# A hybrid mixer block on 8 cores: VectorE one unit behind in the feed-forward, up weights by GpSimd, and waits of TensorE for its own matmuls

**Trace summary.** How to read it: one execution, slowest core, us unless ns; L and a number is a source line. 1 busy time by engine, 2 the same in 40 slices (tenths; PEclk the granted TensorE clock), 3 DMA queues, 4 the chain that set the end, 5 groups by cost and what they waited for, 6 DMA issues and landing times. The chain is left out here.

```text
span 937.4 us, 17983 instructions; the slowest of 8 cores (925.3 to 937.4 us)
## 1 busy us (share of the span) xinstructions
PE 813.8 (87%) x5676; PEld 760.3 (81%) x5676; DVE 629.5 (67%) x981; ACT 492.9 (53%) x904; POOL 278.2 (30%) x376
## 2 busy tenths in 40 slices
PE   2797879999999999999787889788966999997993
PEld 0796769798989897979677779677956999997993
DVE  3873347778787878787876385846477877875443
ACT  4673146575757575748468354534445555553330
POOL 0120035263636363636423000600063344330002
PEclk9987989999999999999789989779977888887997
DMA  6660020102010101011203364322322444454531
GB/s 185 212 181 29 12 69 1 46 1 69 1 46 2 46 2 46 2 46 69 64 6 136 89 205 144 104 68 69 113 89 81 169 163 175 159 183 147 163 93 45
DMA packets 32538, 82.74 MB, mean 88 GB/s; under 512 B 3504, under 2 KB 16560, under 8 KB 32448
## 3 DMA queue, kind: packets, MB, share of 16 engines
q1 hardware_dynamic: 32256, 81.07, 26.9%
q0 software_dynamic: 192, 0.53, 0.1%
HBM read 79.49 MB, written 2.11 MB: 87 GB/s over the span
## 5 line engine op out<-in xcount | busy, mean ns | idle before, releaser
L167 PE MATMUL PS<-blk_h_hi,all_res_whi 128*128 128x258 f32 x480 | 149.4, 311 | 25.6 <-DVE blk_h_lo L1357 13.0
L168 PE MATMUL PS<-blk_h_lo,all_res_whi 128*128 128x258 f32 x480 | 146.2, 305 | 0.0
L169 PE MATMUL PS<-blk_h_hi,all_res_wlo 128*128 128x258 f32 x480 | 145.9, 304 | 0.0
L140 ACT ACTIVATE all_res_whi<-all_res_raw 128x1024 fp32r<-128x1024 f32 (+1 forms) x100 | 109.9, 1101 | 35.6 <-PE PS L169 33.4
L167 PEld LDWEIGHTS PS<-blk_h_hi,all_res_whi 128*128 128x128 f32 x480 | 104.1, 217 | 28.3 <-issue 28.0
L1090 DVE TENSOR_TENSOR_SCAN sb_stick<-sb_leave,sb_start 128x514 f32<-128x514 f32 (+1 forms) x71 | 93.0, 1310 | 21.9 <-ACT sb_leave L997 17.1
L168 PEld LDWEIGHTS PS<-blk_h_lo,all_res_whi 128*128 128x128 f32 x480 | 104.6, 218 | 0.2
L169 PEld LDWEIGHTS PS<-blk_h_hi,all_res_wlo 128*128 128x128 f32 x480 | 104.2, 217 | 0.0
L902 POOL COPY sb_left<-sb_stick 128x2 f32<-128x2 f32 (+1 forms) x71 | 17.6, 248 | 210.7 <-DVE sb_stick L1090 210.7
L167 PE MATMUL PS<-all_h_h,all_res_kw_hi 128*128 128x256 f32 x256 | 75.7, 296 | 1.2 <-ACT sb_u L948 1.2
L154 POOL TENSOR_TENSOR all_res_wlo<-all_res_raw,all_res_whi 128x1024 fp32r<-128x1024 f32 x20 | 50.5, 2526 | 80.9 <-ACT all_res_whi L140 80.9
(11 more groups left out here) (335 smaller groups left out, 2564.3 us busy)
## 6 DMA issues: line engine op xcount, KB each, us to landing
all_res_raw<-w_up SPq DMA_DIRECT2D x44, 512.0 KB, 3.7
all_res_raw<-w_down SPq DMA_DIRECT2D x16, 704.0 KB, 4.5
all_res_raw<-w_kv SPq DMA_DIRECT2D x16, 512.0 KB, 3.7
all_x_x<-xT SPq DMA_DIRECT2D x7, 1024.0 KB, 5.4
all_res_raw<-w_out SPq DMA_DIRECT2D x8, 512.0 KB, 4.3
all_res_raw<-w_q SPq DMA_DIRECT2D x8, 512.0 KB, 4.0
all_res_raw<-w_o SPq DMA_DIRECT2D x8, 512.0 KB, 3.3
own_x<-xT SPq DMA_DIRECT2D x8, 192.0 KB, 7.0
```

What stands on the lines that cost most here:

```text
L140: self.nc.scalar.activation(hi, self.raw[u % self.RAW][:, 0:n], ACT.Copy).then_inc(self.hi_ready, 1)
L167: nc.tensor.matmul(out, wh, xh, start=start, stop=False)
L168: nc.tensor.matmul(out, wh, xl, start=False, stop=False)
L169: return nc.tensor.matmul(out, wl, xh, start=False, stop=stop)
```

**Timings so far.**

| | us |
|---|---|
| median of 3 runs (lowest to highest) | 938.1 (937.71 to 940.17) |
| the profiled execution | 938.98 |
| its span, slowest core (core 1) | 937.4 |
| PE, DVE, ACT, POOL busy on that core | 813.8, 629.5, 492.9, 278.2 |

**Task.**

```python
D_MODEL, SEQ, D_FF, FFN_CONV, XA_HEADS = 1024, 2048, 2816, 3, 4
def conv_gated_ffn(h, w_up, conv_w, conv_b, w_down):
    z = causal_dwconv(h @ w_up, conv_w, conv_b)
    g, up = jnp.split(z, 2, axis=-1)
    return (jax.nn.gelu(g) * up) @ w_down

x = x + rmsnorm(hybrid_mixer(rmsnorm(x, norm_mix_pre), ...), norm_mix_post)
x = x + rmsnorm(memory_cross_attention(rmsnorm(x, norm_xa_pre), rmsnorm(mem, norm_mem), ...), norm_xa_post)
x = x + rmsnorm(conv_gated_ffn(rmsnorm(x, norm_ffn_pre), w_up, conv_w, conv_b, w_down), norm_ffn_post)
```

**Patch.**

`Join`: all eight tiles are joined on DVE (`join`), with one weight unit's subtraction after the fourth; POOL only sums squares in pairs, and later restores (`restore`); the reciprocal (`invert`) is called later, between other steps. `first_two` becomes `first_three`: a third unit, two tiles at a time, from the fifth tile on, and the second averaging right after it. Cross-attention: query(3) has another PSUM bank, the factor is turned ahead of score(0), casts and subtractions of weights are put between the steps one by one, and ACT touches a function early (`table`) so that its table is loaded there. Feed-forward: z is gone; `even` works in place in PSUM, `base` and `taps` read PSUM, the up half's last tap and the gate write PSUM banks 4 and 7 (`gate_bank`); DVE works on taps one unit behind `even`; all up weights from the fifth unit on are subtracted by POOL; ACT's casts run further ahead; the first two down units are subtracted by DVE in its last two up steps; POOL restores after the last up unit. TensorE waits for `used` of all its earlier units ahead of up units 3, 7, ... 43 and ahead of each pair of down units, and takes an up bank again when the taps of the unit six before are done.

```diff
-    ON_POOL = (2, 4, 7)
...
+    def join(self, dve, k):
+        self.nc.vector.tensor_tensor(self.x[:, k], self.x[:, k], self.root_of, ALU.mult).then_inc(self.stretched, 1)
+        dve.wait_ge(self.stretched, k + 1)
+        self.nc.vector.tensor_tensor(self.y[:, k], self.x[:, k], self.y[:, k], ALU.add).then_inc(self.joined, 1)
...
-    def on_vector(self, dve):
+    def on_vector(self, dve, W, upto):
         dve.wait_ge(self.rooted, 1)
         dve.wait_ge(self.copied, KD)
...
+        for k in range(KD + 1):
+            if k < KD:
+                self.join(dve, k)
+            if k >= 1:
+                self.rest(dve, k - 1)
+            if k == 3:
+                W.lo(dve, upto)
+    def invert(self, dve):
         self.nc.vector.reciprocal(self.inverse, self.root_of).then_inc(self.inverted, 1)
     def on_pool(self, pool):
...
+        pool.wait_ge(self.h_lo, KD)
         for k in range(0, KD, 2):
             pool.wait_ge(self.again, k + 2)
             self.nc.gpsimd.tensor_tensor(self.sq[:, k], self.sq[:, k], self.sq[:, k + 1], ALU.add).then_inc(self.paired, 1)
+        pool.wait_ge(self.rooted, 1)
+        self.nc.gpsimd.tensor_tensor(self.square_of, self.root_of, self.root_of, ALU.mult).then_inc(self.root_squared, 1)
+    def restore(self, pool):
         pool.wait_ge(self.inverted, 1)
-        pool.wait_ge(self.joined[0], len(self.mine[0]))
+        pool.wait_ge(self.joined, KD)
         for k in range(KD):
             self.nc.gpsimd.tensor_tensor(self.x[:, k], self.y[:, k], self.inverse, ALU.mult).then_inc(self.restored, 1)
...
-            return PS[:, 5 if n == 2 else n % 2, 0:T]
+            return PS[:, {2: 5, 3: 4}.get(n, n % 2), 0:T]
...
+        def gate_bank(i):
+            return PS[:, (4, 7)[i % 2], 0:OWN]
...
+                def table(function):
+                    nc.scalar.activation(first[:, :], C["eps"][:, :], function)
...
+                W.hi(act, QUERY + 3)
...
+                W.hi(act, QUERY + 4)
                 query(0)
                 query(1)
+                J1.factor_root(act)
                 query(2)
-                J1.factor_root(act)
+                W.hi(act, QUERY + 6)
+                table(ACT.Exp)
                 query(3)
+                W.hi(act, QUERY + 7)
+                exponent(0)
                 query(4)
-                exponent(0)
+                W.hi(act, QUERY + 8)
+                p_cast(0)
                 query(5)
-                p_cast(0)
+                W.hi(act, BACK + 1)
...
+                table(ACT.Sqrt)
...
+                W.hi(act, UP + 3)
...
+                def base(u):
+                    i, half = u // 2, u % 2
+                    act.wait_ge(zed, u + 1)
+                    if i >= 2:
+                        act.wait_ge(u_taps, HALO * (i - 1)) if half else act.wait_ge(gated, i - 1)
+                    nc.scalar.activation(c[:, i % 2, half], up_bank(u)[:, HALO:], ACT.Identity,
+                                         scale=column(C, "ffn_cw", HALO * 2 * FT + half * FT + i),
+                                         bias=column(C, "ffn_cb", half * FT + i)).then_inc(based, 1)
+                W.hi(act, UP + 5)
                 J2.factor_root(act)
-                for i in range(FT):
-                    for half in range(2):
-                        u = 2 * i + half
-                        W.hi(act, UP + u + 3)
-                        act.wait_ge(zed, u + 1)
+                W.hi(act, UP + 6)
+                table(ACT.Gelu_apprx_tanh)
+                for u in range(U):
+                    i, half = u // 2, u % 2
+                    if not half:
                         if i >= 2:
-                            act.wait_ge(gated if half == 0 else a_lo, i - 1)
-                        nc.scalar.activation(c[:, i % 2, half], z[:, i % 2, half, HALO:], ACT.Identity,
-                                             scale=column(C, "ffn_cw", HALO * 2 * FT + half * FT + i),
-                                             bias=column(C, "ffn_cb", half * FT + i)).then_inc(based, 1)
+                            cast(i - 2)
                         if i >= 1:
-                            (cast if half else gelu)(i - 1)
+                            gelu(i - 1)
+                    base(u)
+                    W.hi(act, UP + u + 5)
+                cast(FT - 2)
                 gelu(FT - 1)
+                table(ACT.Sqrt)
                 cast(FT - 1)
...
+                J1.invert(dve)
...
                 def even(u):
+                    dve.wait_ge(W.used, UP + u + 1)
+                    nc.vector.tensor_tensor(up_bank(u), up_bank(u), J2.factor, ALU.mult).then_inc(zed, 1)
+                def taps(u):
                     i, half = u // 2, u % 2
-                    dve.wait_ge(W.used, UP + u + 1)
-                    nc.vector.tensor_tensor(z[:, i % 2, half], up_bank(u), J2.factor, ALU.mult).then_inc(zed, 1)
-                def taps(i, half):
                     done = u_taps if half else g_taps
-                    dve.wait_ge(based, 2 * i + half + 1)
+                    dve.wait_ge(based, u + 1)
                     for j in range(HALO):
                         if j:
                             dve.wait_ge(done, HALO * i + j)
-                        nc.vector.scalar_tensor_tensor(out=c[:, i % 2, half], in0=z[:, i % 2, half, j:j + OWN],
+                        to = gate_bank(i) if half and j == HALO - 1 else c[:, i % 2, half]
+                        nc.vector.scalar_tensor_tensor(out=to, in0=up_bank(u)[:, j:j + OWN],
                                                        scalar=column(C, "ffn_cw", j * 2 * FT + half * FT + i),
                                                        in1=c[:, i % 2, half], op0=ALU.mult, op1=ALU.add).then_inc(done, 1)
                 def gate(i):
                     dve.wait_ge(gelud, i + 1)
                     dve.wait_ge(u_taps, HALO * (i + 1))
-                    nc.vector.tensor_tensor(c[:, i % 2, 1], c[:, i % 2, 1], c[:, i % 2, 0], ALU.mult).then_inc(gated, 1)
+                    nc.vector.tensor_tensor(gate_bank(i), gate_bank(i), c[:, i % 2, 0], ALU.mult).then_inc(gated, 1)
                 def rest(i):
                     dve.wait_ge(a_hi, i + 1)
-                    nc.vector.tensor_tensor(al[:, i], c[:, i % 2, 1], f32(ah[:, i]), ALU.subtract).then_inc(a_lo, 1)
-                W.lo(dve, ON_VECTOR)
+                    nc.vector.tensor_tensor(al[:, i], gate_bank(i), f32(ah[:, i]), ALU.subtract).then_inc(a_lo, 1)
+                W.lo(dve, UP + 4)
...
-                for i in range(FT):
-                    even(2 * i)
-                    taps(i, 0)
-                    if i >= 1:
+                for u in range(U):
+                    i, half = u // 2, u % 2
+                    even(u)
+                    if u >= 1:
+                        taps(u - 1)
+                    if half and i >= 1:
                         gate(i - 1)
-                    even(2 * i + 1)
-                    low(2 * i + 3)
-                    taps(i, 1)
-                    if i >= 1:
-                        rest(i - 1)
+                    if not half and i >= 2:
+                        rest(i - 2)
+                    if u == U - 9:
+                        J2.invert(dve)
+                    if u >= U - 2:
+                        W.one(dve, nc.vector, UP + u + 2)
+                taps(U - 1)
+                rest(FT - 2)
                 gate(FT - 1)
                 rest(FT - 1)
                 for n in range(KD):
-                    for u in range(2 * n + (2 if n else 0), min(2 * n + 4, 2 * KD)):
+                    for u in range(2 * n + 2, min(2 * n + 4, 2 * KD)):
                         W.one(dve, nc.vector, DOWN + u)
+                    dve.wait_ge(J2.restored, n + 1)
                     dve.wait_ge(squared, n + 1)
...
                 H.on_pool(pool)
-                pool.wait_ge(x_in, 16)
                 J1.on_pool(pool)
+                pool.wait_ge(scaled, TN * XH)
+                J1.restore(pool)
                 J2.on_pool(pool)
-                for u in range(ON_VECTOR, DOWN, 2):
+                for u in range(UP + 4, DOWN):
                     W.one(pool, nc.gpsimd, u)
+                J2.restore(pool)
...
-                def first_two(J, bank, freed):
+                def first_three(J, bank, freed, again):
...
+                    def tile(u, k):
+                        wh, wl = units[u]
+                        last = products(nc, bank(u), wh[:, k], wl[:, k], hi[:, k], lo[:, k], k == 0, k == KD - 1)
+                        if k == KD - 1:
+                            last.then_inc(W.used, 1)
                     for k in range(KD):
                         pe.wait_ge(J.h_lo, k + 1)
-                        for u, (wh, wl) in enumerate(units):
-                            last = products(nc, bank(u), wh[:, k], wl[:, k], hi[:, k], lo[:, k], k == 0, k == KD - 1)
-                            if k == KD - 1:
-                                last.then_inc(W.used, 1)
```

(50 more changed lines are left out.)

62 lines of the change are left out of this document (19 added, 43 removed).

**Outcome.** The kernel now needs 2.8% less time.

The changed kernel takes 912.0 us (median of 4 runs, 910.5 to 913.25) against 937.9 before: a ratio of 0.972, 95% interval 0.9696 to 0.9744. Measured once more (x9) it took 913.8 us, ratio 0.9711 (0.9674 to 0.9748). Single executions of most versions run parts of the span at a granted clock of 0.81 on some cores; the comparisons leave out those that are longer by it, and of four runs in which most executions were so (x5 to x8, medians 956.3, 927.0, 928.9 and 920.6 us) only stages of the profile are read.

What follows compares the result with a forecast made beforehand. TensorE at clock 0.81 was taken to bound die 0, waits for weights die 1. Core 1 at clock 1.00 summed to 904.4 us, plus 3.0 and 5.7 for slow stretches and 0.7 around the span: 914 us, range 904 to 927.

Steps and rivals of the forecast that it cites:

- Cross-attention, -9.1: First join to second root: join -2.3, turn's idle -4.0, slow matmuls -2.0, reciprocal +0.5, table load -1.3 us.
- Start of the up stage, -8.5: TensorE's 7.82 us wait for unit 4 shrinks, gaining 6.5 us, and the slow matmuls behind it give 2.0.
- Rate of the up stage, -8.5 on die 1: Up loop: with PSUM operands DVE and GpSimd no longer hold each other; core 6 gains its 8.5 us of idle.
- Added waits, +5.2 and +3.1: TensorE's waits for its own matmuls cost 0.53 us each: ten in the up stage, six in the down stage.
- Up to down, -4.5: Between the stages: 5.99 us idle and 2.0 of slow matmuls go, 3.5 us of waits left; bounds -8 and -1.
- End, -1.3: Ahead of the last root: the Sqrt table load of 1.28 us is moved away.
- Die 0's clock, s = 0.41: Up stage, die 0: a share of 0.41 runs at clock 0.81, costing 5.7 us.
- rival 2: The pauses keep die 0 at clock 1.00 and core 6 sets the time: 912 us; chance 0.15.
- Rival 1: Die 0's clock stays down for nine tenths of the up stage: 921 us; chance 0.25.
- rival 4: Early gains fail: the third units and the turn's idle give nothing (10.6 us): 924 us; chance 0.08.
- Rival 3: TensorE's added wait never holds, so no 8.3 us cost but no pause either: 912 us; chance 0.05.
- Rival 5: Pauses drop the clock to 1.2 GHz behind the added waits in both stages; a third gives 959 us; chance 0.05.

Runs made afterwards that it cites:

- x9: The changed kernel, unchanged, measured again beside three variants on one chip: 913.8 us, ratio 0.9711.
- x5: The kernel before, unchanged, profiled once more: median 956.3 us, most executions partly at clock 0.81.
- x8: The changed kernel with every second up unit from the eighth on subtracted by DVE again, GpSimd the others: median 920.6 us, most executions partly at clock 0.81.
- x11: The changed kernel with the third unit behind the first two again in both joins, instead of in their pauses: 914.5 us, ratio 0.972.
- x3: The changed kernel with the scaled units written to SBUF as before, bases and taps reading them there: 935.3 us, ratio 0.9948.
- x1: The changed kernel without its nineteen added waits of TensorE: 908.9 us, ratio 0.9689.
- x7: The changed kernel with casts of the seventh and eighth up unit early and no added waits: median 928.9 us, most executions partly at clock 0.81.
- x10: The changed kernel with casts of the seventh and eighth up unit early and no added waits, on another chip: 903.7 us, ratio 0.9587.
- x12: The changed kernel without its four small activations that load ScalarE's tables early: 915.7 us, ratio 0.9742.

**Why the prediction came out.**

912.0 against a forecast of 914, inside 904 to 927. Faster was right, and for most of the reasons given, but three terms were mis-sized and the step that was called the deciding one failed. That the total came within 2 us is in part luck. By its parts:

- **Cross-attention, -9.1.** On core 4 the two joins' roots end at 584.3 and 678.5 us before and at 590.9 and 676.3 after: 94.2 to 85.4, -8.8 (-10.1 on the mean of die 1). The turn's idle went as said, the table load too. Of the joins the size was right (third unit 15.8 us after the root, forecast 16.1), the reason only in part: the matmuls put into the pauses are worth little (x11), and by the rows the rest comes from DVE without GpSimd beside it and from the third unit's weights being ready.
- **Start of the up stage, -8.5: mis-sized.** "I work out 1.3 us left" was 3.3, and the slow matmuls behind it stayed: on core 4 at 0.50 for 5.6 us. Core 6 had the same 3.3 us and kept 1.00, its stage 126.8 us instead of 129.4. The sum left out that DVE's small product of the halo has two SBUF operands and stood 1.80 us behind GpSimd, though the earlier trace rows show two such operations standing. Instead of 8.5 the step gave 4.5 on most cores.
- **Rate of the up stage, -8.5 on die 1: right in its reason, mis-sized.** The waits for GpSimd are gone from the loop, and DVE's operations take what the earlier trace rows let expect. x3 shows the reason, x8 that GpSimd's larger share isn't part of it. But the window 723.00:849.00 of the earlier trace rows reaches past core 6's last up matmul, which ended at 846.7: 2.3 of the 8.5 us lie behind it and are counted again in the step from up to down. And a wait for GpSimd, like an added one, costs more than its idle: on core 6 the steps around the waits in the loop were 10.8 us longer in all than steps of 0.12, where the idle was 6.2. The two errors go against each other.
- **Added waits, +5.2 and +3.1.** The up stage's is right: 5.2 us (x1). The down stage's is **mis-sized**: 0. There an averaging stands between the last matmul of a unit and the wait, so the matmul is done by then; the prediction saw this for the first wait of the up stage and overlooked it here.
- **Up to down, -4.5.** The idle of 5.99 us became 0.96; from the last up to the last down matmul core 6 went from 73.8 us (846.7 to 920.5) to 70.5 (820.2 to 890.7), -3.3, where forecast were -4.5 + 3.1 = -1.4. On the mean of die 1 it was -2.4.
- **End, -1.3.** Right (x12).
- **Die 0's clock, s = 0.41: failed.** It was 0 in the up stage, and not by the pauses, as rival 2 had it, since x1, x7 and x10 have none. The 0.81 of the earlier trace rows belongs to single executions: x5 shows it on two cores and not on their neighbours. In the up stage it cost the kernel before under 2 us (140.9 against 139.0), since at 1.00 it waits for weights. The choice drew a mean out of one execution's stretches.

Three of the misses nearly cancel: 914 - 2.3 (clock) - 3.1 (down waits) + 4.0 (start) = 912.6. The time of the slowest core also holds the part ahead of the joins. From the end of the first join's root to its own end a core of die 1 gained 24.8 to 31.9 us, 27.1 on the mean, where 25.9 were forecast for core 6; one of die 0 gained 32.4 on the mean, where 33.0 were forecast without 0.81. Core 4, which now ends last, reached that root 6.6 us later than before.

Rival 1 (0.81 stays) and rival 4 fell. Rival 2 named the time, 912 us, and the clock, but its reason fell. Rival 3 fell by the row at 723.72. Rival 5, the pauses that drop the clock, fell too: ten pauses of 0.26 us, nine of them in 111.4 us at a granted clock of 1.00. The Trainium skill, "TensorE: Matmul & The Clock Gate", section "A second HAM failure mode: psum-queue depth-cycling", tells of frequent micro-idles between groups of matmuls that make the clock swing; pauses this short and this rare did not. One sign that was to show the forecast wrong did come: 0.50 in the up stage, for 5.6 us at its start, behind the idle of 3.3 us and not behind the added waits.

Open is why 0.81 was in the up stage in both profiles of the kernel before, on some cores, and in none of the eleven profiles of the changed kernel and its variants, though three of them (x7, x8, x12) had it ahead of that stage. In x5 the two cores had it from 545 us on already, in the part that no version changes. Chance or a cause, these runs don't say.

**What to carry to other kernels.**

When two engines hold each other up by their SBUF operands, give the busy one's operands a place outside SBUF before moving work between the engines: here a PSUM operand was worth 18 us with GpSimd at every unit (147.00 against 129.40). With the PSUM operand the moved work brought nothing more (x8); with an SBUF operand the moved work made the stage longer than in the kernel before (147.00 against 139.00). A wait for one's own last matmul costs 0.5 us where matmuls would follow back to back, twice the idle that the profile shows, and nothing where an averaging stood between; take it out unless runs with and without it show what it is for. Before reasoning from a clock in one profile, look at a second profile and at neighbouring cores.

**What the runs showed of the hardware.**

Two cores of a die can be granted 0.81 for 119 us while the other two keep 1.00 on the same instructions (x5). And the same idle of 3.3 us was followed by 0.50 on core 4 and by 1.00 on core 6 of one execution. A DVE product of 128x2 with two SBUF inputs took 1.80 us beside GpSimd's subtraction, and a tap with two SBUF inputs and a PSUM output stood like one with an SBUF output (1759 and 1320 ns on the mean, x3), while operations with one PSUM input took 410 to 493 ns.
